# Weighting a unit's experts behind the second dot product of the next unit, with the sums one expert later

**Profiler page.** The page is one execution under the profiler, slowest core; times in us unless marked ns, Lnnn a source line. Parts: engine busy times, 40 slices in busy tenths (PEclk is TensorE's granted clock), DMA queues, the critical chain, the costliest instruction groups (busy, mean ns, idle before and its releaser), DMA issues. The chain is left out here.

```text
span 4024.8 us, 39323 instructions
## 1 busy us (share of the span) xinstructions
PE 2989.4 (74%) x11794; PEld 1697.2 (42%) x11794; DVE 3012.1 (75%) x6485; ACT 865.8 (22%) x1753; POOL 2400.1 (60%) x2129
## 2 busy tenths in 40 slices
PE   6757787678786788778777778688777878653875
PEld 3743455236532455236532455236432555211531
DVE  2458886788578986888678976888578975888582
ACT  2111212231121312221131211231131211220112
POOL 1017775577556775577556765577556765575550
PEclk9879899998989899989999999989998899986678
DMA  5069999999999999999999999999999999998975
GB/s 165 32 232 404 348 367 396 399 371 361 373 359 416 349 377 378 386 365 364 389 373 416 341 381 356 386 360 354 387 378 416 336 376 361 377 352 296 352 279 198
DMA packets 453858, 1399.43 MB, mean 348 GB/s; under 512 B 44130, under 2 KB 55682, under 8 KB 453651
## 3 DMA queue, kind: packets, MB, share of 16 engines
q0 software_dynamic: 297216, 1082.26, 69.9%
q1 hardware_dynamic: 156434, 314.66, 21.1%
HBM read 1386.84 MB, written 9.93 MB: 347 GB/s over the span
## 5 line engine op out<-in xcount | busy, mean ns | idle before, releaser
L700 POOL DMA_INDIRECT uring<-in_peer_u_dram,eidx x1024 | 1196.2, 1168 | 929.6 <-issue 528.3
L712 POOL DMA_INDIRECT vring<-in_peer_v_dram,eidx x1024 | 1172.2, 1145 | 596.1 <-PE peer_acc L1038 302.1
L1038 PE MATMUL peer_acc<-vring,dg 128*128 128x512 f32 x2368 | 1229.6, 664 | 353.9 <-ACT dg L1086 324.3
L1737 DVE CUSTOM_DVE_ANT_0 uring<-uring,px 128x1024 f32<-128x1024 f32 x1024 | 1240.1, 1222 | 64.2 <-DMA uring<-in_peer_u_dram,eidx 39.7
L1038 PEld LDWEIGHTS peer_acc<-vring,dg 128*128 128x128 f32 x2368 | 477.0, 213 | 946.7 <-issue 541.1
L795 PE MATMUL bank<-wbuf,xT 128*128 128x512 f32 (+3 forms) x1440 | 665.0, 605 | 210.4 <-DMA wbuf<-in_w_in_dram 134.2
L1730 DVE SCALAR_TENSOR_TENSOR accv<-vring,pact,accv 128x1024 f32<-128x1024 f32 x424 | 545.5, 1287 | 73.8 <-issue 70.4
L795 PEld LDWEIGHTS bank<-wbuf,xT 128*128 128x128 f32 (+1 forms) x1440 | 258.7, 189 | 604.3 <-issue 268.7
L900 PE MATMUL bank<-xT,wbuf 128*128 128x128 f32 (+1 forms) x2304 | 293.9, 285 | 53.9 <-DMA wbuf<-in_peer_wq_dram 51.5
L900 PEld LDWEIGHTS bank<-xT,wbuf 128*128 128x128 f32 x2304 | 286.0, 205 | 78.6 <-DMA wbuf<-in_peer_wq_dram 63.5
L1086 ACT ACTIVATE dg<-ident,pact 128x128 f32<-128x128 f32 x592 | 200.4, 392 | 483.4 <-DVE pact L1718 483.0
(11 more groups left out here) (296 smaller groups left out, 3199.5 us busy)
## 6 DMA issues: line engine op xcount, KB each, us to landing
wbuf<-in_w_in_dram SPq DMA_DIRECT2D x198, 512.0 KB, 11.6
wbuf<-in_peer_wq_dram SPq DMA_DIRECT2D x144, 512.0 KB, 9.5
wbuf<-in_w_out_dram SPq DMA_DIRECT2D x72, 512.0 KB, 10.6
wbuf<-in_ple_gate_w_dram SPq DMA_DIRECT2D x72, 512.0 KB, 7.0
uring<-in_peer_u_dram,eidx POOLq DMA_INDIRECT x1024, 7.6
vring<-in_peer_v_dram,eidx POOLq DMA_INDIRECT x1024, 7.8
wbuf<-in_ple_w_dram SPq DMA_DIRECT2D x18, 512.0 KB, 10.7
ms<-in_shift_mu_dram SPq DMA_DIRECT2D x9, 896.0 KB, 10.5
```

Source lines behind the costliest of these rows:

```text
L700: gp.indirect_dma_start(uring[:, s, :], None, peer_u, expert_rows(n, j)).then_inc(sig(f"u{s}_full"), 16)
L712: gp.indirect_dma_start(vring[:, s, :], None, peer_v, expert_rows(n, j)).then_inc(sig(f"v{s}_full"), 16)
L1038: last = mm(acc[c][:, :], dg[:, n % 2, at, :], vring[:, s, c * 512:(c + 1) * 512], start=(n + at == 0), stop=(n == UNITS - 1 and j == pe_e ...
L1737: v.tensor_tensor_reduce(out=uring[:, s, :], in0=uring[:, s, :], in1=px[:, :], scale=1.0, scalar=0.0, op0=ALU.mult, op1=ALU.add, accum_out ...
```

**Old kernel.**

- time, median of 3 runs: 4047.27 us (4023.92 to 4052.77)
- span of the profiled execution: 4024.8 us
- TensorE matmuls: 2989.4 us busy, 74%
- VectorE: 3012.1 us busy, 75%
- ScalarE: 865.8 us busy, 22%
- GpSimd (issuing gathers): 2400.1 us busy, 60%
- DMA: 1399.43 MB, mean 348 GB/s

**Computes.**

```python
def block(args):
    x_b, e_b, g_b = args
    u_rows = jnp.take(U, e_b, axis=0)
    act = jax.nn.gelu(jnp.einsum('tkd,td->tk', u_rows, x_b).astype(jnp.float32), approximate=False) * g_b
    v_rows = jnp.take(V, e_b, axis=0)
    return jnp.einsum('tk,tkd->td', act.astype(v_rows.dtype), v_rows)
```

**Modification.**

`weigh` on VectorE and `diagonals` on ScalarE move from the first expert of the next unit to the second. On VectorE the sum of expert e of a unit moves from the place of expert e of the next unit to that of expert e+1; the sums of experts 2 and 3 both stand behind the fourth dot product. On TensorE, whose sums already stood one expert later, the table `LATER` gives the same places as before.

```diff
+LATER = ((), (0,), (1,), (2, 3))
...
 (TensorE, expert)
-                if n and j - 1 in pe_experts(n - 1):
-                    sum_v(i, n - 1, j - 1)
-                if n and j == UNIT - 1 and j in pe_experts(n - 1):
-                    sum_v(i, n - 1, j)
+                for e in LATER[j] if n else ():
+                    if e in pe_experts(n - 1):
+                        sum_v(i, n - 1, e)
...
 (ScalarE, expert)
-                if j == 0 and n:
+                if j == 1 and n:
                     diagonals(i, n - 1)
...
 (VectorE, expert)
-                if n and j == 0:
+                if n and j == 1:
                     weigh(i, n - 1)
-                if n and j in ve_experts(n - 1):
-                    sum_v(i, n - 1, j)
+                for e in LATER[j] if n else ():
+                    if e in ve_experts(n - 1):
+                        sum_v(i, n - 1, e)
```

**Predicted.** The prediction took the kernel to be bound by its transfers where the change acts (DMA engines busy 0.97, 372 GB/s). About 25 us of gain and as much loss left 4047 us, with a range of 3985 to 4115 us.

**After the run.** New time over old: 1.0211, so slower.

| | before | after |
|---|---|---|
| median of the runs compared | 4038.36 us (4 runs, 4023.92 to 4052.77) | 4123.87 us (4 runs, 4121.3 to 4127.28) |
| ratio, 95% interval | | 1.0211 (1.0184 to 1.0239) |
| span of the profiled execution | 4024.8 us | 4119.1 us |
| TensorE matmuls busy | 2989.4 us | 3029.2 us |
| VectorE busy | 3012.1 us | 3012.9 us |

The kernel became 2.1% slower, by 85.5 us. It does the same work: VectorE's busy time is the same within a microsecond, and the bytes moved are the same. The time is in waits. TensorE's matmuls, the same number of them, were busy for 39.8 us more; how much of that reached the end can't be read from the sum.

What follows compares the result with a forecast made beforehand.

Steps and rivals of the forecast that it cites:

- VectorE's wait for the gelu: On VectorE, a second dot product before the weighting would remove about 60 us of the 113.4 us wait in 53 pieces.
- The scaled identities would come 2.8 us later: On ScalarE, the identities would come later by one expert, about 2.8 us, while TensorE's sums keep their place.
- TensorE's slack in the 166 units without a wait: At TensorE's sums, 166 of 256 units would lose most of their slack; TensorE already waits 90 times, 324.3 us.
- The slower rival: TensorE's wait grows 1.4 us in 166 units, 230 us; half reaches V gathers and end, 4160 us; slower by over 1%: 0.30.
- VectorE's V slots would be freed too late: VectorE would free its V slots one expert later, where before they came free directly behind the dot product freeing U slots.
- with full DMA queues both sides are mostly absorbed: With the DMA queues full, about 25 us of gain and as much loss would remain, leaving the time at 4047 us.

**Why the prediction was wrong.**

The forecast was no change, 4047 us with a range of 3985 to 4115 us; the kernel took 4123.9 us, 85.5 us more than the kernel before beside it.

The main cause: the gate weighting, now behind the second dot product, makes the scaled identities 3.5 us later in the mean (7.0 to 10.5 us behind the start of a unit's fourth dot product). TensorE's sums kept their place in its queue, so TensorE stood still at them for 528.0 us in 155 pieces, where it had been 324.3 us in 90, and the matmuls of the other stages stood still behind them. With TensorE's sums moved one expert back as well, and the weighting still late, the kernel took 4069.0 us instead of 4123.9, and the loss was 0.9% instead of 2.1%. That is 55 us, more than half of the loss. By which path the late weighting costs the rest, some 30 us, was not found. The moved sums on VectorE are no part of it: moved alone, they left the time at 4031.6 us beside 4035.7 us.

Point by point:

- VectorE's wait for the gelu would lose about 60 us. It lost 50.6 us (113.4 to 62.8). Right in mechanism and nearly in size. Its worth was misjudged: 25 us of it were to reach the end, but VectorE's whole idle time grew by 93.5 us, as waits for TensorE's and ScalarE's results in the other stages replaced it.
- The scaled identities would come 2.8 us later, and TensorE's slack in the 166 units without a wait would mostly be lost. Right in kind: 3.5 us later, and 65 more waits, about two fifths of the 166. The slower rival put the growth at 230 us and it was 203.7; it let half of that reach the end, 115 us, where 85.5 were measured. Its time of 4160 us was nearer than the forecast of 4047 us, but not for its reason. It named the V gathers as the way to the end, and when TensorE's sums alone were moved back, 55 us went away although the V gathers came no earlier and GpSimd waited for V slots almost as long (352.4 and 91.8 us, against 366.4 and 94.3). What stood behind the late sums were matmuls of other stages, which the prediction didn't name.
- VectorE's V slots would be freed too late. The wait came (1.9 to 94.3 us) and cost nothing: with its sums brought forward and only the weighting late it fell to 8.5 us, and the kernel still took 4115.7 us.
- The step that failed is "with full DMA queues both sides are mostly absorbed", which put gain and loss at 25 us each, so at nothing together; measured were 85.5 us of loss. It took a mean for the whole: from 400 to 3600 us the DMA engines were busy for 0.97 of the time at 373 GB/s, but the queues were full only in a part of each block. In units 3 to 8 of the fourth block the rate was 415 GB/s, TensorE's wait for the identities rose from 3.6 to 19.8 us, and the units took 76.4 us before and 76.3 us after, as the step would have it. In units 9 to 25 the rate was 366 GB/s, and they took 229.8 us instead of 222.8. What the delay cost there was the standing of TensorE, with other stages' matmuls behind it, which the DMA share did not tell. The rings of U and V hold two units; their gathers are issued only when VectorE and TensorE free slots, at the pace of the common program order. The Trainium skill, Perfetto Trace Analysis, Roofline, puts the ceiling of a core's 16 DMA engines at about 435 GB/s; by that figure 373 GB/s is an estimated 86%, and the fastest slice of the page, 416 GB/s, agrees that the mean rate was below what the engines can carry.
- TensorE's clock was left out of the sum. Its busy time rose by 39.8 us for the same 11,794 matmuls, a sum's matmul took 680 ns in the mean instead of 664, and the mean granted clock fell from 0.893 to 0.876. What that costs the kernel was not parted from the waits, but it is no part of the 55 us: with TensorE's sums moved too, the clock stayed at 0.876. In both kernels a stretch behind a long stand had a granted clock of 0.50, which is 1.2 GHz. Windows of 4 us around the first sum at the start of unit 16, before and then after (the last three columns are TensorE's clock, the DMA share and GB/s):

```profile
1831.00:1835.00 4.00, 3.96 (x6) 1.90 (x7) 2.73 (x5) 0.00 (x0) 2.85 (x3) 0.50 1.01 404
```

```profile
1874.00:1878.00 4.00, 3.44 (x4) 1.51 (x5) 4.00 (x6) 0.50 (x2) 3.08 (x4) 0.50 1.02 412
```

Four matmuls of a sum took 3.78 us there, behind 6.72 and 7.58 us without matmuls, and 1.98 us a little earlier in the kernel after, where other matmuls had run just before them.

**What to carry to other kernels.**

When a producer moves later in a common program order, look at its consumers on every engine and try moving them with it. Here a sum that waited at the head of TensorE's queue delayed the matmuls of other stages behind it. That cost 55 us, while the 50.6 us of wait that the move spared on VectorE didn't shorten the kernel. Look at the waits of all engines, since a wait that goes on one may come back as several on others; but a wait that grows need not cost anything, as GpSimd's 94.3 us for VectorE's sums did not. And don't judge by the mean DMA share of a long stretch: compare the rate in GB/s, stage by stage, with the highest that the same kernel reaches. In the block looked at, the delay was free where it was reached (415 GB/s) and cost time where it wasn't (366 GB/s).

**What was not expected of the hardware.**

- A DMA share of 0.97 had room in it: from 400 to 3600 us of the kernel before the rate was 373 GB/s, and 416 GB/s in the fastest slices of the same stretch. A stretch at the highest rate reads over 1: units 3 to 8 of one block have 1.03 at 415 GB/s, and the two windows above 1.01 and 1.02 at 404 and 412 GB/s.
- TensorE did not take matmuls of another stage from behind a sum that waited (7.58 us at the start of unit 16 of the changed kernel). The Trainium skill, TensorE: Matmul & The Clock Gate, Architectural detail: the array is 16× 32×32, not 1× 128×128, describes its queue as a partial reorder window that can pull weight loads ahead of matmuls in flight. Here the waiting instruction was a weight load itself, and in this trace no load passed it: the load of the waiting sum started at 1874.55 us, behind 7.77 us of standing and with its first matmul, and those of the next stage behind it. That stage's first matmuls had had their input since 1865.81 us, when VectorE finished it, and ran at 1878.13 us. The loads of the changed kernel:

```profile
1874.55 0.50 PEld L1039 LDWEIGHTS peer_acc<-vring,dg 128*128 128x128 f32 x2 [7.77 <-ACT dg L1086]
...
1877.28 0.34 PEld L952 LDWEIGHTS bank<-ms 128*128 128x128 f32 x1 [0.52 <-issue]
```
